# A fused encoder block on eight cores: FF1's direct units four steps further behind the mixing, with a third tile of transposed x1

## The diff under test

The units start four steps later (step 11 in place of 7) and the loop has four steps more. The turned x1 takes turns in three tiles, the third at the place that the products' first x1 tile uses, which is therefore loaded in step 67 and not in step 24. At the start, the loads of blocks 1 and 2 and of the spatial weights wait for landings of w_in, ScalarE's last w_in cast and the first casts of w_out change places with exponentials, and VectorE does block 1's first bias addition already in step 0. The last two blocks of x1 are turned into bf16 by ScalarE in place of a DMA. Two of the four sums of each of FF1's last eight weight parts go to GpSimd, ahead of its w_ff2 sums. The x1 sums of the products' first group come four steps later, and the stores of the w_ff2 sums ten products later. What the semaphores' new names alone bring is cut.

```diff
@@ -59,7 +59,7 @@
     NG = T // 1024
-    STEPS = NB + 10
+    STEPS = NB + 14
     NU = 8 * NJ
@@ -148,7 +148,9 @@
     assert M.off <= X1T1 - 2048
-    M.off = X1T1
+    M.off = X1T1 - 2048
+    x1T.append(M.tile("x1T2", BF16, [8, 512]))
+    assert M.off == X1T1
     mixT = M.tiles("mixT", BF16, [8, 128], 2)
@@ -312,8 +315,12 @@
-        u = 2 * (b - 3) + k
+        u = 2 * (b - 7) + k
         return u if 0 <= u < NU else None
+    def x1_tile(j):
+        return x1T[(j + 1) % 3]
@@ -514,7 +521,10 @@
                 return
-            e.wait_ge(x1b_in[r % 2], 16 * (r // 2 + 1))
+            if r < NB - 2:
+                e.wait_ge(x1b_in[r % 2], 16 * (r // 2 + 1))
+            else:
+                e.wait_ge(x1b_a, r - NB + 3)
             if r + 2 < NB:
@@ -555,7 +565,7 @@
                 ins = e.matmul(psH[u % 2], lhsT=w1q[fc // 4][:, c, (fc % 4) * 128:(fc % 4 + 1) * 128],
-                               rhs=x1T[j % 2][:, c, :], start=(c == 0), stop=(c == 7))
+                               rhs=x1_tile(j)[:, c, :], start=(c == 0), stop=(c == 7))
             ins.then_inc(f_mm, 1)
@@ -595,7 +605,11 @@
             if g == 0:
-                e.wait_ge(ws_d, 4 * (k + 1))
+                if k < 4:
+                    e.wait_ge(ws_d, 4 * (k + 1))
+                else:
+                    e.wait_ge(ws_d, 16 + 2 * (k - 3))
+                    e.wait_ge(ws_p, 2 * (k - 3))
             if i == 0:
@@ -707,12 +721,15 @@
         warm(AF.Exp, 1)
-        for i in (1, 3, 5):
+        def in_cast(i):
             e.wait_ge(wi_in[i], 16)
             e.activation(out=wi_dst(i), in_=wi_st[i], func=AF.Copy).then_inc(wi_act, 1)
-            if i == 1:
-                e.wait_ge(sk_in, 16)
-                e.activation(out=esink, in_=esink, func=AF.Exp).then_inc(esink_a, 1)
+        in_cast(1)
+        e.wait_ge(sk_in, 16)
+        e.activation(out=esink, in_=esink, func=AF.Exp).then_inc(esink_a, 1)
+        in_cast(3)
@@ -759,17 +776,24 @@
+        def x1_cast(r):
+            if not NB - 2 <= r < NB:
+                return
+            e.wait_ge(y2_d, r + 1)
+            e.wait_ge(tx_mm, r - 1)
+            e.activation(out=x1b[r % 2], in_=ybuf[r % 4], func=AF.Copy).then_inc(x1b_a, 1)
         def x1_copy(r):
...
             e.wait_ge(tx_mm, r + 1)
-            if s == 0 and j < 2:
-                wait_wi_cast(e, 4 + j)
+            if s == 0 and j < 3:
+                wait_wi_cast(e, 4 + (j + 1) % 3)
             elif s == 0:
-                e.wait_ge(f_mm, 8 * (j - 1))
-                e.wait_ge(x1t_out[j % 2], 16 * (j // 2))
-            e.activation(out=x1T[j % 2][:, :, s * 128:(s + 1) * 128], in_=psT, func=AF.Copy).then_inc(xcp_a, 1)
+                e.wait_ge(f_mm, 8 * (j - 2))
+                e.wait_ge(x1t_out[(j - 3) % 2], 16 * ((j - 3) // 2 + 1))
+            e.activation(out=x1_tile(j)[:, :, s * 128:(s + 1) * 128], in_=psT, func=AF.Copy).then_inc(xcp_a, 1)
@@ -787,22 +811,28 @@
-        def out_cast():
+        def out_cast(c):
             e.wait_ge(small_in, 80)
-            for c in range(0, 8, 2):
-                e.wait_ge(wo_in[c // 2], 32)
-                e.activation(out=w_out_bf[:, c, :], in_=wo_st[c], func=AF.Copy,
-                             scale=gcol[:, c:c + 1]).then_inc(wo_act, 1)
+            e.wait_ge(wo_in[c // 2], 32)
+            e.activation(out=w_out_bf[:, c, :], in_=wo_st[c], func=AF.Copy,
+                         scale=gcol[:, c:c + 1]).then_inc(wo_act, 1)
...
             queries(t)
-            expo(t - 1, 1)
+            if t != 1:
+                expo(t - 1, 1)
             mix_copy(t - 2)
...
             vals(t)
+            if t == 0:
+                expo(0, 1)
+                in_cast(5)
+            elif t == 1:
+                out_cast(0)
+                out_cast(2)
             relu(unit_at(t - 5, 1))
@@ -810,8 +840,10 @@
             x1_copy(t - 3)
+            x1_cast(t - 2)
             if t == 1:
-                out_cast()
+                out_cast(4)
+                out_cast(6)
@@ -1038,18 +1070,27 @@
+        def a_sum_rest(p):
+            a11, a12, a21, a22 = a_part(p)
+            s1, s2, s4 = a_sums(p)
+            n = 16 + 2 * (p - 8)
+            e.wait_ge(ws_p, 2 * (p - 8) + 1)
+            e.tensor_tensor(out=s2, in0=s1, in1=a11, op=ALU.subtract).then_inc(ws_d, 1)
+            e.wait_ge(ws_d, n + 1)
+            e.tensor_tensor(out=s4, in0=a12, in1=s2, op=ALU.subtract).then_inc(ws_d, 1)
         def a_sum(p):
...
             n = 4 * (p - P0)
-            e.wait_ge(w1_in[p // 2], 64 if p < 8 else 16)
+            if p >= 8:
+                a_sum_rest(p)
+                return
+            e.wait_ge(w1_in[p // 2], 64)
             if p == P0:
                 e.wait_ge(sg3_p, NB)
-            elif p == 8:
-                e.wait_ge(tr_mm, NB)
-            elif p == 10:
-                e.wait_ge(mix_mm, 2 * NB)
             e.tensor_tensor(out=s1, in0=a21, in1=a22, op=ALU.add).then_inc(ws_d, 1)
@@ -1099,6 +1143,8 @@
             biased(t, 1)
+            if t == 0:
+                biased(1, 0)
             attn_den(t - 1, 1)
@@ -1110,11 +1156,13 @@
             if t == 1:
-                out_cast()
+                out_cast(5)
+                out_cast(7)
             if NB + 2 <= t < NB + 6:
                 a_sum(P0 + t - NB - 2)
-                b_sum(0, 2 * (t - NB - 2))
-                b_sum(0, 2 * (t - NB - 2) + 1)
+            if NB + 6 <= t < NB + 10:
+                b_sum(0, 2 * (t - NB - 6))
+                b_sum(0, 2 * (t - NB - 6) + 1)
         def h_sums(i, first, after):
@@ -1301,23 +1349,26 @@
         def w1_cast(q):
-            e.dma_start(out=w1x[q - 4], in_=w_ff1[q]).then_inc(w1x_out, 16)
+            e.dma_start(out=w1x[q - 4], in_=w_ff1[q]).then_inc(wc_out, 16)
...
             for q in range(2):
-                e.dma_start(out=w2x[2 * (k % 4) + q, :, w], in_=src[:, q]).then_inc(w2c_out, 16)
+                e.dma_start(out=w2x[2 * (k % 4) + q, :, w], in_=src[:, q]).then_inc(wc_out, 16)
...
                allow_small_or_imprecise_dtypes=True).then_inc(iota_p, 1)
-        for b in range(3):
-            x_load(b)
-        e.dma_start(out=flat2(wsT), in_=ws_t).then_inc(ws_in, 16)
+        x_load(0)
         e.wait_ge(idn_d, 4)
...
                allow_small_or_imprecise_dtypes=True).then_inc(iota_p, 1)
+        e.wait_ge(wi_in[4], 16)
+        x_load(1)
+        e.dma_start(out=flat2(wsT), in_=ws_t).then_inc(ws_in, 16)
+        e.wait_ge(wi_in[6], 16)
+        x_load(2)
         e.wait_ge(c_dve, 1)
@@ -1329,7 +1380,7 @@
         def x1_half(m):
-            if not live(m):
+            if not 0 <= m < NB - 2:
                 return
@@ -1388,6 +1439,18 @@
+        for p in range(8, 16):
+            a11, a12, a21, a22 = a_part(p)
+            s1, s2, s4 = a_sums(p)
+            e.wait_ge(w1_in[p // 2], 16)
+            if p == 8:
+                e.wait_ge(tr_mm, NB)
+            elif p == 10:
+                e.wait_ge(mix_mm, 2 * NB)
+            e.tensor_tensor(out=s1, in0=a21, in1=a22, op=ALU.add).then_inc(ws_p, 1)
+            e.wait_ge(ws_p, 2 * (p - 8) + 1)
+            e.tensor_tensor(out=a21, in0=a11, in1=a21, op=ALU.subtract).then_inc(ws_p, 1)
         for n in range(32):
@@ -1502,7 +1565,9 @@
                 x1t_store((t - 8) // 4)
-            if t == 24:
+            if t == NB + 3:
+                e.wait_ge(f_mm, 8 * (NJ - 2))
+                e.wait_ge(x1t_out[(NJ - 3) % 2], 16 * ((NJ - 3) // 2 + 1))
                 set_load(0, 0)
@@ -1533,13 +1598,14 @@
                 e.wait_ge(x1s_out[m % 4], 16 * (m // 4 + 1))
-                e.wait_ge(x1b_in[m % 2], 16 * (m // 2 + 1))
+                if m < NB - 2:
+                    e.wait_ge(x1b_in[m % 2], 16 * (m // 2 + 1))
             for j in range(NJ - 2, NJ):
...
-        w2_turn = {2 * n: n for n in range(1, 33)}
+        w2_turn = {10 + 2 * n: n for n in range(1, 33)}
         for i in range(NQ):
...
             if i == 0:
```

More of the change, by code:

```diff
@@ L274, in build_nc @@
                          "mixcp_a", "xcp_a", "esink_a", "y_ap", "warm_a"))
-    c_dve, idn_d, bias_t, rsum_d, lb_d = (sem(n) for n in ("c_dve", "idn_d", "bias_t", "rsum_d", "lb_d"))
+    c_dve, idn_d, bias_t, lb_d = (sem(n) for n in ("c_dve", "idn_d", "bias_t", "lb_d"))
     sb_d, bn6_d, mv_d, vn_d, sg1_d, sgn_d, den_d, rec_d, attn_d, an_d = (
@@ L281, in build_nc @@
         sem(n) for n in ("madd_d", "bn1_d", "mv1_d", "y1_d", "y2_d", "hsq_d"))
-    ws_d, bs_d, ud_d, hq_d, hs_d = (sem(n) for n in ("ws_d", "bs_d", "ud_d", "hq_d", "hs_d"))
+    ws_d, ws_p, bs_d, ud_d, hq_d, hs_d = (sem(n) for n in ("ws_d", "ws_p", "bs_d", "ud_d", "hq_d", "hs_d"))
     p_mm, y1_a, rq_a, hq_a = (sem(n) for n in ("p_mm", "y1_a", "rq_a", "hq_a"))
@@ L297, in build_nc @@
     x1b_in = sems("x1b_in", 2)
+    x1b_a = sem("x1b_a")
     x1t_out = sems("x1t_out", 2)
@@ L300, in build_nc @@
     w2_in = sems("w2_in", 2)
-    w1x_out, w2e_in, w2l_in, w2c_out = (sem(n) for n in ("w1x_out", "w2e_in", "w2l_in", "w2c_out"))
```

(24 more changed lines are left out.)

## What the kernel has to compute

```python
D_MODEL, SEQ, BATCH = 1024, 8192, 8        # 8 query heads of 64, 2 key/value heads, window 128
proj = x @ w_in                            # columns [q 512 | k 128 | v 128 | u 512 | v_g 512]
attn = banded_window_attention(q, k, v, sink)          # blocks of 128, each against 3 blocks of keys
gu, gv = gelu(gu), gelu(gv)
sgu  = gu * (w_spatial @ LN(gv) + b_spatial)           # per chunk of 128 positions, 8 channel groups
mix  = concat(rms_norm(attn), rms_norm(sgu)) @ w_out
x1   = LN1(ALPHA * x + mix)
h    = square(relu(x1 @ w_ff1))                        # 1024 -> 4096
out  = LN2(ALPHA * x1 + h @ w_ff2)                     # 4096 -> 1024
```

## Baseline

| what | value |
| --- | --- |
| median of three runs | 2512.41 us |
| the profiled execution | 2512.64 us, span of its slowest core 2511.1 us |
| spans of the eight cores | 2500.2 to 2511.1 us |
| PE busy | 2418.4 us (96%) |
| DVE busy | 1807.4 us (72%) |
| ACT busy | 1284.3 us (51%) |
| POOL busy | 1046.4 us (42%) |
| granted TensorE clock, mean | 0.985 |
| chain that ended last | PE 91%, DMA 3%, issue 2%, DVE 2% |

### Its profile

How to read it: one execution, slowest core, us unless ns; L and a number is a source line. 1 busy time by engine, 2 the same in 40 slices (tenths; PEclk the granted TensorE clock), 3 DMA queues, 4 the chain that set the end, 5 groups by cost and what they waited for, 6 DMA issues and landing times.

```text
span 2511.1 us, 51554 instructions; the slowest of 8 cores (2500.2 to 2511.1 us)
## 1 busy us (share of the span) xinstructions
PE 2418.4 (96%) x15852; PEld 1219.1 (49%) x15852; DVE 1807.4 (72%) x2941; ACT 1284.3 (51%) x2086; POOL 1046.4 (42%) x1239
## 2 busy tenths in 40 slices
PE   3899999999999999979999999999999999999998
PEld 2455555555555555533444444444444444444443
DVE  3778888888888888868777777776666566666665
ACT  3677777777777777745666666663010010100100
POOL 1444544544444444422333331001555555555554
PEclk8899999999999999989999999999999999999999
DMA  9555556666445554456666666367454544545442
GB/s 266 114 142 131 145 149 159 158 161 154 127 126 135 135 135 132 128 171 184 185 186 185 182 177 206 123 224 258 151 184 155 198 167 169 184 153 200 167 169 101
DMA packets 191386, 412.83 MB, mean 164 GB/s; under 512 B 12816, under 2 KB 119312, under 8 KB 178576
## 3 DMA queue, kind: packets, MB, share of 16 engines
q1 hardware_dynamic: 146576, 254.59, 30.6%
q0 software_dynamic: 27728, 61.09, 13.7%
q10 hardware_dynamic: 16816, 93.85, 10.3%
HBM read 260.85 MB, written 169.87 MB: 172 GB/s over the span
## 4 chain that ended last, share of the span: by engine, by line
PE 91%; DMA 3%; issue 2%; DVE 2%; POOL 1%; ACT 1%; SPq 1%; DVEq 0%; ACTq 0%; POOLq 0%
PE psum L630 30%; PE psum L582 21%; PE psum L543 9%; PE psum L557 9%; PE psum L445 4%; PE psum L417 4%; PE psum L458 4%; PE psum L470 2%; PE psum L483 2%; PE psum L511 1%; DMA wsf<-ws_s 1%; PE psum L525 1%; PE psum L431 1%; PE psum L429 1%; DMA x1b<-ybuf 1%
## 5 line engine op out<-in xcount | busy, mean ns | idle before, releaser
L630 PE MATMUL psum<-w1q,hT 128*128 128x512 bf16 x1984 | 445.7, 380 | 3.0 <-DMA w1q<-w2x 3.0
L860 ACT ACTIVATE x1r<-x1r,stats 128x1024 f32<-128x1024 f32 x62 | 77.0, 1241 | 682.3 <-DVE stats L1226 674.8
L582 PE MATMUL psum<-xS,w1q 128*128 128x512 bf16 x1536 | 380.2, 379 | 6.7 <-DVE u L1160 6.7
L630 PE MATMUL psum<-ext,hT 128*128 128x512 bf16 x1536 | 342.0, 379 | 0.0
L1285 POOL TENSOR_SCALAR stats<-stats 128x1 f32<-128x1 f32 x320 | 95.1, 297 | 588.6 <-DVE stats L1220 237.6
L1211 DVE SCALAR_TENSOR_TENSOR x1r<-psum,x1r 128x512 f32<-128x512 f32 x320 | 208.3, 684 | 151.0 <-PE psum L630 149.5
L630 PEld LDWEIGHTS psum<-w1q,hT 128*128 128x128 bf16 x1984 | 194.5, 98 | 238.6 <-issue 5.7
L706 ACT ACTIVATE pT<-sS 128x1024 bf16<-128x1024 f32 x190 | 200.1, 1053 | 191.5 <-DVE sS L890 191.5
L582 PE MATMUL psum<-xS,ext 128*128 128x512 bf16 x1152 | 295.6, 379 | 0.0
L1399 POOL TENSOR_TENSOR w2o<-w2st 128x256 bf16<-128x256 f32 x160 | 133.0, 862 | 285.3 <-DMA w2st<-w_ff 285.3
L543 PE MATMUL psum<-w_out_bf,mixT 128*128 128x512 bf16 x1024 | 251.4, 390 | 0.0
(11 more groups left out here) (125 smaller groups left out, 3898.1 us busy)
## 6 DMA issues: line engine op xcount, KB each, us to landing
hT<-hsc ACTq DMA_DIRECT2D x60, 1024.0 KB, 7.1
hsc<-hq SPq DMA_DIRECT2D x96, 512.0 KB, 3.3
ybuf<-x SPq DMA_DIRECT2D x64, 512.0 KB, 4.2
x1s<-ybuf SPq DMA_DIRECT2D x64, 512.0 KB, 2.8
out<-x1r SPq DMA_DIRECT2D x31, 1024.0 KB, 4.0
x1r<-x1s ACTq DMA_DIRECT2D x29, 1024.0 KB, 5.6
xT<-xt POOLq DMA_DIRECT2D x64, 256.0 KB, 4.1
x1b<-ybuf POOLq DMA_DIRECT2D x64, 256.0 KB, 4.7
```

The lines of the kernel that those rows point to most:

```text
L582: ins = e.matmul(bank(4 * (i % 2) + z), lhsT=lhs[:, c, :], rhs=rhs[:, c, :], start=(c == 0 and not onto), stop=(c == 3), skip_group_check= ...
L630: ins = e.matmul(ps, lhsT=lhs[:, kc, :], rhs=w2s(kc, w), start=(kc == 0 and not onto), stop=(kc == 15), skip_group_check=onto)
```

## Forecast, written ahead of the run

PE was taken to set the time, with mixing steps lacking units a chain of waits through other engines. Terms 3.6 + 13.8 - 6.5 - 4 + 4 gave +11 us, 2523 us, range 2509 to 2534 us; within 2% 0.97.

## Timing with the edit

Run time went up by 0.75%.

The changed kernel takes 2529.04 us in its profiled execution, against 2512.64 us before; the ratio of the times is 1.0075, with a 95% interval of 1.0064 to 1.0086. That is 0.75% of 2512 us, 18.8 us, slower. The direction was forecast, and the time lies in the range, but the forecast sum was only +11 us.

The account below looks back on a forecast made before the run.

Parts of the forecast that it names:

- first mechanism: Mixing and behind it: units held back four steps shorten no early step, +3.6 us, and eight return unhidden, +13.8 us.
- the start: First reads: projection weights land earlier, but ScalarE's last weight cast stands behind a waiting exponential; +4 us, between -5 and +9.
- the weight sums on GpSimd: Start of the products: GpSimd takes half the sums off VectorE, where PE waited 5.7 us; 4 us back.
- A step without units: Mixing steps 7 to 10: a chain of waits, 17.1 us against 16.2 with two units; some 0.9 us longer each, +3.6 together.
- The eight units come back in the open: Behind the mixing, where nothing hides them: eight units at 1.73 us each, +13.8 us.
- The third tile: Steady mixing steps: removes no wait, since PE had none for x1T there.
- The last two blocks of x1 cast on ScalarE: x1's last two rows: ScalarE copy replaces a DMA that PE waited 8.1 us for in two waits; 6.5 us back.

## Review

### Why the prediction was right in direction and too small in size

The main cause of the slower time is that eight of FF1's direct units lost the steps that hid them. With nothing but the units four steps later and the third tile, the kernel took 2520.7 us against 2505.6 us, +15.2 us; with the whole change but the units back in step 7 it took 2506.6 us, against 2521.9 us for the whole change. The prediction had this as its first mechanism, in two terms. What failed are two other terms: the start, forecast at +4 us, cost 9.3, and the weight sums on GpSimd, forecast to give back 4 us, gave back nothing.

- **A step without units is no shorter than one with them.** Forecast: 17.1 us against 16.2 us, so +3.6 us for four steps. This held in kind: with the units moved, the steps without units took 16.9 to 17.2 us on the cores read, and the whole stretch of mixing steps grew by 2.0 us, on the eight cores with the whole change and on cores 0 to 3 with the move alone (by 3.4 us on cores 0 to 3 with the whole change, so the 2.0 is not sharp). The reason given, that such a step is a chain of waits through the other engines, is half of it. PE's mixing product does wait for ScalarE's copy of the turned mix, this for VectorE's scaling of the attention, and this for GpSimd's root. But PE's two waits come to only 1.58 + 1.00 = 2.6 us of the 17.1, and two units need 2 x 1.73 = 3.5 us. The rest is the clock, which the prediction did not name: behind the waits the granted clock was 0.50, the level of 1.2 GHz (0.90 over the whole step, and 1.00 in a step with units), and the first eight mixing products took 3.1 us where they took 1.73 with units. By the estimate of 1.4 us for this, the same chain at the full clock would take about 15.7 us, less than the 16.2 us with units. So the units pay for themselves in part by keeping PE from idling. No run takes the clock and the gaps apart.
- **The eight units come back in the open.** Forecast: 8 x 1.73 = 13.8 us. The move alone lengthened the stretch from the last turning of x1 to the products from 19.5 to 34.3 us, +14.8 us, and the chain shows the units there back to back. The third tile bought nothing against this: PE had no wait for x1's tiles to lose.
- **The last two blocks of x1 cast on ScalarE.** Forecast: 6.5 us back. The stretch from the last mixing product to the last turning fell from 16.2 to 8.2 us, 8.0 us back: the landing of the DMA is replaced by a copy of 1.06 us. With the units moved alone, which keeps the DMA, the stretch stayed at 16.0 us.
- **GpSimd takes half of the weight sums.** Forecast: 4 us back in the products. The products did get 4.7 us shorter, but with the sums put back on VectorE they grew by only 1 to 2 us, so most of that is not the sums'; which part of the change gives it isn't shown. And the forecast left out what the sums cost next door. This step failed. While GpSimd sums, VectorE's bf16 sums take 1.37 us and not 0.42, and its square of a unit 1.63 us and not 0.69; the evacuation of the next unit waits for the square and PE 2.83 us for the evacuation, and the granted clock behind this wait is 0.66 for 4 us. The stretch behind the mixing took 37.0 us with GpSimd's sums and 32.9 us without them, 4.1 us. The whole change with these sums put back on VectorE took 2521.4 us (two executions) against 2521.9 us: the term of the sum is zero and not -4, as far as two executions tell. The Trainium skill, in "SBUF — State Buffer", section "Who interferes with whom", says that a VectorE instruction with two inputs in SBUF contends with a GpSimd instruction that reads SBUF. The trace agrees: the sums and the square, which are all that VectorE ran in those microseconds, have two SBUF inputs, and with GpSimd silent they are back at 0.42 and 0.69 us.
- **The start.** Forecast: +4 us, at most +9. It is +9.3 us (65.5 to 74.8 us to the first mixing product), so this term was sized at less than half. The cause was named: ScalarE's cast of the last part of w_in stands behind an exponential that needs the load of the spatial weights, wsf. But part of the cost was written off against earlier loads. With ScalarE's order of step 0 put back and the late first reads and VectorE's early bias addition kept, the first mixing product started at 64.7 us and the kernel took 2512.0 us, 9.9 us less than the whole change. So wsf's landing at 38.55 us in place of 42.76 us didn't shorten the path: the exponential still waits for it, and the cast, the gv product, the gelus and block 1's projections follow one after the other, where in the kernel before most of them was done while wsf was on its way (its gv product began at 39.58 us, that of the whole change at 46.53).

By these figures the sum is 9.3 + 2.0 - 8.0 + 17.9 - 4.7 - 0.1 = +16.4 us by the stages' medians, and 15.0 us with the 1.4 us that are saved behind the last matmul, beside 18.8 us by the ratio; the two profiled executions differ by 16.4 us. Against the forecast of +11 us, and with the products' 4.7 us set against the 4 us forecast for them, the start brings +5.3, GpSimd's interference +4.1, the steps without units -1.6, the cast on ScalarE -1.5 and the products -0.7.

What stays open: which part of the start's reordering alone makes the 9.9 us, the cast or the exponential in front of the gelus, wasn't tried apart; what shortens the products beyond the 1 to 2 us of the sums; and how the loss of a step without units divides between PE's gaps and its clock, for which there is only the estimate from rows.

### What to carry to other kernels

Work that fills the gaps of a chain of waits is free only where the chain is; before it is moved in a software pipeline, count the steps with gaps that it leaves and the steps without gaps that it enters, since every unit that falls off the end costs its full time. Filling such gaps can also pay through the clock: look at the granted clock of a step with and without the filling before calling the filling merely free. An engine that works in program order should do what is ready ahead of what waits for the last load of a start, and earlier loads bring nothing if such a wait is put in front of ready work. Before an elementwise sum goes to GpSimd, look at what VectorE does in the same microseconds and who waits for it.

### What the runs showed of the hardware

Two bf16 sums of 128x512 side by side on VectorE and GpSimd slow VectorE's down by a factor of three: 0.42 us alone, 1.37 us beside GpSimd's of 1.15 to 1.59 us. GpSimd's own grow far less: the first one, before VectorE's began, took 1.15 us. The bf16 square of an f32 tile on VectorE grows from 0.69 to 1.63 us. The four sums of one weight part, all on VectorE, took 1.37 + 1.19 + 1.37 + 1.37 = 5.3 us of it while GpSimd summed other parts, and 4 x 0.42 = 1.7 us while GpSimd was silent.

A step of the mixing in which PE waited 1.58 and 1.00 us had a granted clock of 0.50 in the 2 us from 193.6 us on, right behind these waits, and its first eight products of 128x512 took 0.39 us each; a step with PE busy throughout had 1.00, and 0.22 us each. Behind a wait of 2.83 us in the run of units the granted clock was 0.66 for 4 us.
